# Layer-norm sums of y over the model tiles: from VectorE to GpSimd (two-layer streaming encoder, one core)

## Chip, cores and metric

One Trainium2 chip, one of its cores. The metric is the device time of one execution in microseconds (us). The engines are called PE (TensorE), DVE (VectorE), ACT (ScalarE), Pool (GpSimd) and SP (the queue that loads weights).

## What is computed

Two layers of a hybrid encoder over 576 tokens (512 of a prompt, 64 of a sample), model width 1024, hidden width 2816. Each layer has four layer norms, and these are what the change touches:

```
def layer_norm(x, g, b):
    mu = mean(x)                      # over the 1024 model channels
    var = mean(square(x - mu))
    return (x - mu) * rsqrt(var + 1e-5) * g + b

def encoder_layer(x, ...):
    x = layer_norm(ALPHA * x + 0.5 * swiglu(x, ffn1...), g[0], b[0])
    x = layer_norm(ALPHA * x + mixer(x), g[1], b[1])          # four head groups
    x = layer_norm(ALPHA * x + cross_attention(x, mem), g[2], b[2])
    x = layer_norm(ALPHA * x + 0.5 * swiglu(x, ffn2...), g[3], b[3])
```

## The kernel before

The activations stay in SBUF, channels on the partitions: `y` is 8 model tiles (n = 0 to 7) of 128 channels by 576 tokens. A layer norm works on two halves of 288 tokens (h = 0 and 1), so most of its instructions are 128x288. A hardware loop runs over the two layers; each layer has norm 0 (behind the first feed-forward part), norm 1 (behind the mixer), norm 2 (behind cross attention) and norm 3 (behind the second feed-forward part): eight norms, sixteen halves.

All matmuls are made in three passes of split operands (x_hi, x_lo, w_hi, w_lo). The weights come as 348 units of 128x1024 into a ring of three buffers. Pool splits each unit in two instructions, w_hi (L1829) and w_lo (L1831), in `unit`; PE waits for the split (`unit_there`), and Pool waits, before it splits a unit, until PE has begun the unit that frees the buffer.

The order of each engine's work is written out by hand; engines meet by counting semaphores. Around a norm it is this:

- PE, `down_last`: the tiles of the last down projection, half 0 (n = 0 to 7), then half 1, into two PSUM pairs D0 and D1 by turns. Behind the tiles (1,0) and (1,1) stands `stats(j, 0)`: it waits for `y_summed` and `stats_ready`, and averages the two sums over the partitions with a matmul each (L445).
- DVE, `add_down_norm`: `add(h, n)` (L1378) adds a tile from PSUM to `y`; `sum_y(h, n)` (L1390) adds `y[:, n]` to the running sum `s1` (scratch3); `variance` (L1396 to L1403) makes the variance from the two averages, and its L1398 squares the mean; then, for each tile, `centre` (L1406) subtracts the mean, `scale` (L1413) multiplies by 1/sigma, and `lo` (L1417) makes x_lo.
- ACT, `norm`: `square(n)` (L940) squares `y[:, n]` into one of two buffers (it waits until Pool has used that buffer), Ln and Exp make 1/sigma (L945, L946), and two copies per tile with gain and bias (L953) make x_hi and the new `y`.
- Pool, `norm_sums`: `squares_sum(j, 0)` adds the seven squares of half 0 to `s2` (scratch4, L1850), then two weight units are split, then `squares_sum(j, 1)`, then a third unit. Behind norm 3 both halves' sums stand one behind the other, and the units of the next layer after them.
- PE, `proj_first`: begins the next projection as the tiles of x_hi and x_lo come (`x_ready`, one per tile and half); it needs the first two units at its start and the third from tile 6 of half 0 on. Behind half 0 stands `stats(j, 1)`.

In DVE's order the sums of half 0 stand between the adds. Those of half 1 stand between `scale`, `centre` and `lo` of half 0; in norm 3 (`early=True`) they stand between the adds of half 1.

Of the kernel before, what the change touches and what calls it, by code (L numbers as in the profile page):

```python
# [25 lines left out]
ALU = mybir.AluOpType  # L26
# [58 lines left out]
    "pairA_full": 70, "pairA_free": 70, "pairB_full": 60, "pairB_free": 60, "pairD0_full": 175,  # L85
    "pairD0_free": 175, "pairD1_full": 173, "pairD1_free": 173, "x_hi_done": 64, "x_ready": 64,
    "h_hi_done": 54, "h_ready": 54, "sq_done": 64, "s2_added": 48, "var_done": 8, "rstd_done": 8,
    "ln_scaled": 64, "dve_step": 349, "act_step": 74, "stats_ready": 8, "y_summed": 8, "gw_split": 1,
    "conv": 2, "rows": 1, "rowexp": 2, "c.states": 2, "c.sq": 2, "a.probs": 12, "a.pv": 10, "b.turned": 4,
    "b.states": 2, "b.sq": 2, "x.probs": 10, "x.pv": 8, "xp_free": 1, "lam_ln": 1, "lam4": 1, "d.tanh": 2,  # L90
    "d.sqrt": 2, "d.out": 2, "rows_in": 1, "lf_ln": 1, "c.dT": 4, "c.rstd": 2, "c.out": 2, "a.nmax": 12,
    "a.exp": 12, "b.rstd": 2, "b.out": 2, "x.nmax": 10, "init": 0, "ysc": 20,
# [16 lines left out]
def build_program(nc, io, counts):  # L109
    made = {}  # L110
    with ExitStack() as ctx:
# [5 lines left out]
        def counted(name, pre=0):  # L117
            c = Count(sem(name), name, counts, pre)
            sem_list.append(c)
            return c  # L120
# [119 lines left out]
        s2_added = counted("s2_added")  # L240
        var_done = counted("var_done")
# [1029 lines left out]
        def _(dve):  # L1271
# [14 lines left out]
            with dve.Fori(0, DEPTH) as l:  # L1286
# [73 lines left out]
                def add_down_norm(j, label, early=False):  # L1360
# [21 lines left out]
                    def sum_y(h, n):  # L1382
                        if n:
                            if n == 1:
                                freed((label, h, 0))
                            else:
                                need(("sum", h, n - 1))
                            freed((label, h, n))
                            a = y[:, 0] if n == 1 else s1
                            i = v.tensor_tensor(half(s1, h), half(a, h), half(y[:, n], h), ALU.add)  # L1390
                            inc(i, E("y_summed")) if n == KT - 1 else mark(i, ("sum", h, n))

# [27 lines left out]
                    for n in range(KT):  # L1420
                        add(0, n)
                        if n:
                            sum_y(0, n - 1)
                    sum_y(0, KT - 1)
# [3 lines left out]
                    if early:  # L1428
                        for n in range(2, KT):
                            add(1, n)  # L1430
                            sum_y(1, n - 1)
                        sum_y(1, KT - 1)
# [11 lines left out]
                    for n in range(2, KT):  # L1444
                        scale(0, n)
                        if n + 1 < KT:
                            centre(0, n + 1)
                        if not early:
                            sum_y(1, n - 1)
                        lo(0, n - 1)  # L1450
                    lo(0, KT - 1)
                    if not early:
                        sum_y(1, KT - 1)
# [363 lines left out]
        def _(pool):  # L1817
            with pool.Fori(0, DEPTH) as l:
# [22 lines left out]
                def squares_sum(j, h):  # L1841

                    c = slice(h * HT, h * HT + HT)
                    for n in range(1, KT):

                        pool.wait_ge(sq_done.sem, sq_done.value(l, KT * (2 * j + h) + n + 1))
# [6 lines left out]
                def norm_sums(j, u):  # L1853

                    squares_sum(j, 0)
                    unit(u)
                    unit(u + 1)
                    squares_sum(j, 1)
                    unit(u + 2)
# [14 lines left out]
                squares_sum(3, 0)  # L1874
                squares_sum(3, 1)
# [236 lines left out]
```

## Time and profile before

| | |
|---|---|
| median of 3 runs | 2963.58 us (2953.4 to 2963.95) |
| the profiled execution, first to last instruction | 2967.5 us |
| PE busy | 2658.6 us (90%) |
| DVE busy | 1359.9 us (46%) |
| Pool busy | 1311.3 us (44%) |
| ACT busy | 596.0 us (20%) |
| mean granted PE clock | 0.933 of full speed |

The profile gives no time of the profiled execution beside its span; the span is 3.9 us above the median of the runs. Times inside the trace count from the start of the span. A row of a timeline has the start in us, the duration in us, the engine, the line and the operation; "x4" is four instructions that were merged, and the duration is then from the start of the first to the end of the last.

### The profile page before, as it was taken

What the parts mean: (1) busy time and instruction counts of PE and PEld (TensorE: products, weight loads), DVE (VectorE), ACT (ScalarE), POOL (GpSimd) and SP (SyncE); (2) the same over time, 40 slices, a digit from 0 to 9 for tenths busy, and PEclk for the clock granted to TensorE, in tenths of its full rate; (3) what the DMA queues carried; (4) which work ended last, traced back from release to release, by engine and by line L of the source; (5) the groups of instructions that cost most, each with busy time, mean ns of one, the idle gap of its engine ahead of it and who ended that gap; (6) DMA issues with size and microseconds to landing.
All of it is one profiled execution on the core that took longest, in us unless ns stands there. A gap on an engine that the chain in (4) does not pass through costs nothing.

```text
span 2967.5 us, 49276 instructions
## 1 busy us (share of the span) xinstructions
PE 2658.6 (90%) x18582; PEld 2493.6 (84%) x18582; DVE 1359.9 (46%) x1981; ACT 596.0 (20%) x1114; POOL 1311.3 (44%) x812
## 2 busy tenths in 40 slices
PE   5999997998986699999899999888988867999995
PEld 5999996876856599999799999887777656999994
DVE  2333337644547733333643333466355477333336
ACT  1000004321314420000220000243123154000003
POOL 3555554422315355555545555543122233655552
PEclk9999998988978799999999999988799787999997
DMA  5222221212111022222122222111021010222221
GB/s 205 79 85 78 84 83 42 68 36 75 51 43 66 30 72 85 79 84 83 59 80 85 78 85 83 66 51 57 29 82 69 32 52 22 93 82 81 85 78 39
DMA packets 61676, 208.77 MB, mean 70 GB/s; under 512 B 6776, under 2 KB 13944, under 8 KB 60280
## 3 DMA queue, kind: packets, MB, share of 16 engines
q1 hardware_dynamic: 52480, 187.66, 18.9%
q10 hardware_dynamic: 9080, 19.58, 1.8%
q8 instruction: 70, 1.15, 0.2%
q14 instruction: 46, 0.38, 0.0%
HBM read 198.81 MB, written 9.98 MB: 70 GB/s over the span
## 4 chain that ended last, share of the span: by engine, by line
PE 77%; DVE 13%; issue 5%; ACT 3%; ACTq 1%; DMA 1%; POOL 0%; DVEq 0%; POOLq 0%
PE pairA L311 23%; PE pairB L311 20%; PE pairD L311 20%; PE pairD L332 2%; PE pairD L514 2%; PE pairA L332 1%; PE pairD L516 1%; PE pairB L332 1%; DVE y L1413 1%; DVE y L1406 1%; DVE scratch L1390 1%; ACT y L953 1%; DMA y<-in_x 1%; DVE y L1378 1%; DVE scratch L1398 1%
## 5 line engine op out<-in xcount | busy, mean ns | idle before, releaser
L1829 POOL TENSOR_SCALAR w_hi<-w_raw 128x1024 fp32r<-128x1024 f32 x348 | 376.6, 1082 | 1429.1 <-PE pairA L311 444.2
L1831 POOL TENSOR_TENSOR w_lo<-w_raw,w_hi 128x1024 fp32r<-128x1024 f32 x348 | 840.7, 2416 | 29.0
L1339 DVE SCALAR_TENSOR_TENSOR y<-y,small,pairD 128x576 f32<-128x576 f32 x320 | 260.8, 815 | 621.2 <-PE pairD L311 621.2
L311 PE MATMUL pairA<-x_hi,w_hi 128*128 128x288 f32 x1728 | 373.7, 298 | 2.4 <-ACT pc L981 2.4
L311 PE MATMUL pairA<-x_lo,w_hi 128*128 128x288 f32 x1728 | 370.6, 296 | 0.0
L311 PE MATMUL pairA<-x_hi,w_lo 128*128 128x288 f32 x1728 | 370.2, 296 | 0.0
L311 PE MATMUL pairB<-x_hi,w_hi 128*128 128x288 f32 x1632 | 354.2, 299 | 15.6 <-DVE scratch L1318 12.4
L311 PE MATMUL pairD<-h_hi,w_hi 128*128 128x288 f32 x1472 | 325.9, 304 | 32.6 <-DVE y L1356 11.6
L311 PE MATMUL pairB<-x_lo,w_hi 128*128 128x288 f32 x1632 | 351.0, 297 | 0.0
L311 PE MATMUL pairB<-x_hi,w_lo 128*128 128x288 f32 x1632 | 350.8, 297 | 0.0
L311 PE MATMUL pairD<-h_lo,w_hi 128*128 128x288 f32 x1472 | 321.6, 301 | 0.0
L311 PE MATMUL pairD<-h_hi,w_lo 128*128 128x288 f32 x1472 | 321.3, 301 | 0.0
L925 ACT ACTIVATE h_hi<-scratch 128x576 fp32r<-128x576 f32 x88 | 60.4, 686 | 1120.3 <-DVE scratch L1318 1120.3
L311 PEld LDWEIGHTS pairA<-x_hi,w_hi 128*128 128x128 f32 x1728 | 279.4, 189 | 4.5 <-ACT pc L981 2.9
L311 PEld LDWEIGHTS pairB<-x_hi,w_hi 128*128 128x128 f32 x1632 | 265.3, 190 | 17.9 <-DVE scratch L1318 12.9
L311 PEld LDWEIGHTS pairA<-x_lo,w_hi 128*128 128x128 f32 x1728 | 279.2, 189 | 0.0
L311 PEld LDWEIGHTS pairA<-x_hi,w_lo 128*128 128x128 f32 x1728 | 279.0, 189 | 0.0
L311 PEld LDWEIGHTS pairD<-h_hi,w_hi 128*128 128x128 f32 x1472 | 243.9, 194 | 39.3 <-DVE y L1356 12.9
L311 PEld LDWEIGHTS pairB<-x_lo,w_hi 128*128 128x128 f32 x1632 | 264.9, 190 | 0.0
L311 PEld LDWEIGHTS pairB<-x_hi,w_lo 128*128 128x128 f32 x1632 | 264.5, 190 | 0.0
L1318 DVE SCALAR_TENSOR_TENSOR scratch<-scratch,pairB 128x576 f32<-128x576 f32 x88 | 66.4, 754 | 404.2 <-PE pairB L311 362.8
L311 PEld LDWEIGHTS pairD<-h_lo,w_hi 128*128 128x128 f32 x1472 | 244.0, 194 | 0.0
(348 smaller groups left out, 3730.5 us busy)
## 6 DMA issues: line engine op xcount, KB each, us to landing
w_raw<-in_stream SPq DMA_DIRECT2D x348, 512.0 KB, 3.3
y<-in_x ACTq DMA_DIRECT2D x2, 1152.0 KB, 19.5
out_ak<-pa ACTq DMA_DIRECT2D x2, 1152.0 KB, 5.4
out_y<-y SPq DMA_DIRECT2D x2, 1152.0 KB, 4.9
mem_hi<-mem_dram ACTq DMA_DIRECT2D x2, 1024.0 KB, 4.7
mem_lo<-mem_dram ACTq DMA_DIRECT2D x2, 1024.0 KB, 6.8
cst<-in_consts SPq DMA_DIRECT2D x1, 1740.0 KB, 13.2
tb_dram<-in_rel ACTq DMA_DIRECT2D x2, 768.0 KB
```

What stands on the lines that cost most here:

```text
L311: ins.append(mm(out[0:m, half, 0:n], wt, mv_[:, c:c + n], start=(start and i == 0), stop=(stop and i == 2)))
L332: ins.append(mm(out[:, h, 0:HT], wt[:, s, b], mv_[:, c], start=(start and i == 0), stop=(stop and i == 2)))
L514: i = mm(o[r, cols], lhs, dT[:, h, tok], start=True, stop=(t == 0))
L516: i = mm(o[r, cols], cs[r, p, st, HD:P] if den else cs[r, p, st, 0:HD], qw[r, p, tok], start=False, stop=True)
L925: f(h_hi[:, j % 2], hf[:, 0:TOK], ACT.Copy).then_inc(h_hi_done.sem, 1)
L953: i = f(dst[:, n, c], y[:, n, c], ACT.Identity, bias=prm[:, 32 + 8 * j + n:33 + 8 * j + n], scale=prm[:, 8 * j + n:8 * j + n + 1])
L1318: v.scalar_tensor_tensor(out=hf[:, 0:TOK].rearrange("p (a n) -> p a n", a=2), in0=sil[j % 2][:, 0:TOK].rearrange("p (a n) -> p a n", a=2), ...
L1339: v.scalar_tensor_tensor(out=y[:, n].rearrange("p (a n) -> p a n", a=2), in0=y[:, n].rearrange("p (a n) -> p a n", a=2), scalar=ysc, in1=p ...
L1378: v.scalar_tensor_tensor(out=half(y[:, n], h), in0=half(y[:, n], h), scalar=ysc, in1=DD[n % 2].t[:, h, 0:HT], op0=ALU.mult, op1=ALU.add)\
L1390: i = v.tensor_tensor(half(s1, h), half(a, h), half(y[:, n], h), ALU.add)
L1829: pool.tensor_scalar(w_hi[:, j], w_raw[:, j], 1.0, 0.0, ALU.mult, ALU.add).then_inc(unit_hi, 1)
L1831: pool.tensor_tensor(w_lo[:, j], w_raw[:, j], w_hi[:, j].bitcast(F32), ALU.subtract)\
```

## The change

In each half of each norm the seven additions that make the sum of y over the model tiles are taken out of DVE's order. Pool makes them, in `sums`, which stands in the place of `squares_sum`: for each n it adds first `y[:, n]` to s1, then the square to s2. Pool waits for DVE's add of the tile by the PSUM pair's `free` count, and for its own addition before by the new count `y_added`. `dve_step` counts 48 fewer steps per layer. Nothing else is moved.

```
 def add_down_norm(j, label, early=False):          # DVE
-                    def sum_y(h, n):
-                        if n:
-                            if n == 1:
-                                freed((label, h, 0))
-                            else:
-                                need(("sum", h, n - 1))
-                            freed((label, h, n))
-                            a = y[:, 0] if n == 1 else s1
-                            i = v.tensor_tensor(half(s1, h), half(a, h), half(y[:, n], h), ALU.add)
-                            inc(i, E("y_summed")) if n == KT - 1 else mark(i, ("sum", h, n))
...
                     for n in range(KT):
                         add(0, n)
-                        if n:
-                            sum_y(0, n - 1)
-                    sum_y(0, KT - 1)
                     add(1, 0)
                     add(1, 1)
                     variance(0)
                     if early:
                         for n in range(2, KT):
                             add(1, n)
-                            sum_y(1, n - 1)
-                        sum_y(1, KT - 1)
...
                         scale(0, n)
                         if n + 1 < KT:
                             centre(0, n + 1)
-                        if not early:
-                            sum_y(1, n - 1)
                         lo(0, n - 1)
                     lo(0, KT - 1)
-                    if not early:
-                        sum_y(1, KT - 1)
                     variance(1)
```

```
-                def squares_sum(j, h):                      # Pool
+                def sums(j, h):
                     c = slice(h * HT, h * HT + HT)
+                    label = [("ffn", 0), ("mix", 3), ("cross", 0), ("ffn", 1)][j]
+                    freed_of(pool, l, (label, h, 0))
                     for n in range(1, KT):
+                        freed_of(pool, l, (label, h, n))
+                        if n > 1:
+                            pool.wait_ge(y_added.sem, y_added.value(l, y_added.n))
+                        a = y[:, 0] if n == 1 else s1
+                        inc(pool.tensor_tensor(s1[:, c], a[:, c], y[:, n, c], ALU.add),
+                            E("y_summed") if n == KT - 1 else y_added)
                         pool.wait_ge(sq_done.sem, sq_done.value(l, KT * (2 * j + h) + n + 1))
                         if n > 1:
                             pool.wait_ge(s2_added.sem, s2_added.value(l, s2_added.n))
                         a = sil[0] if n == 1 else s2
                         inc(pool.tensor_tensor(s2[:, c], a[:, c], sil[n % 2][:, c], ALU.add),
                             stats_ready if n == KT - 1 else s2_added)
```

How it stands in the order of the engines. First Pool, from the first sum of a norm on (scratch3 is s1, scratch4 is s2, scratch0 and scratch1 hold the squares), before:

```order
L1850 TENSOR_TENSOR scratch4<-scratch0,scratch1 128x288 [waits sq_done]
L1846 REGISTER_ALU
L1848 ISA [waits sq_done]
L1850 TENSOR_TENSOR scratch4<-scratch4,scratch0 128x288 [waits s2_added]
L1848 REGISTER_ALU [waits sq_done]
L1850 TENSOR_TENSOR scratch4<-scratch4,scratch1 128x288 [waits s2_added]
```

and in the changed kernel:

```order
L865 ISA [waits pairD0_free]
L1833 TENSOR_TENSOR scratch3<-y 128x288 [waits pairD1_free]
L1835 ISA
L1839 TENSOR_TENSOR scratch4<-scratch0,scratch1 128x288 [waits sq_done]
L865 REGISTER_ALU
L1831 ISA [waits pairD0_free]
L1833 TENSOR_TENSOR scratch3<-scratch3,y 128x288 [waits y_added]
L1835 REGISTER_ALU
L1839 TENSOR_TENSOR scratch4<-scratch4,scratch0 128x288 [waits s2_added,sq_done]
```

Pool has fourteen additions in each half where it had seven, an addition to s1 ahead of each addition to s2; the weight units behind them keep their places.

Then DVE, behind the adds of half 1, where x_lo of half 0 is made (scratch2 is the mean, scratch5 is 1/sigma), before:

```order
L1413 TENSOR_TENSOR y<-y,scratch5 128x288 [waits dve_step]
L1406 TENSOR_TENSOR y<-y,scratch2 128x288
L1374 REGISTER_ALU
L1390 TENSOR_TENSOR scratch3<-scratch3,y 128x288 [waits pairD0_free,dve_step]
L1416 REGISTER_ALU
L1417 TENSOR_TENSOR x_lo<-y,x_hi 128x288 [waits x_hi_done]
```

and in the changed kernel:

```order
L1403 TENSOR_TENSOR y<-y,scratch5 128x288 [waits dve_step]
L1396 TENSOR_TENSOR y<-y,scratch2 128x288
L1406 REGISTER_ALU
L1407 TENSOR_TENSOR x_lo<-y,x_hi 128x288 [waits x_hi_done]
```

One instruction of four per tile is gone from DVE here; the order of the others is the same.

## Rows read from the trace of the kernel before

**Rows 1.** The page's busy times of each engine and instruction counts.

```profile
PE 2658.6 (90%) x18582; PEld 2493.6 (84%) x18582; DVE 1359.9 (46%) x1981; ACT 596.0 (20%) x1114; POOL 1311.3 (44%) x812
```

**Rows 2.** Windows of the eight norms: first norm; sum of all (length, busy us by engine).

```profile
447.00:505.00 58.00, 42.81 (x228) 38.10 (x229) 48.53 (x92) 27.41 (x54) 22.48 (x20) 0.79 0.08 28
...
sum 440.00, PE 305.75 PEld 268.97 DVE 370.78 ACT 213.22 POOL 169.91; mean PE 38.22 PEld 33.62 DVE 46.35 ACT 26.65 POOL 21.24
```

**Rows 3.** Chain that ended last, inside 455 to 464 us (start, us, what).

```profile
460.13 0.77 PE pairD L445 x2
...
461.42 1.92 DVE scratch L1398
```

**Rows 4.** Groups of instructions on DVE: the additions that the change moves.

```profile
L1390 DVE TENSOR_TENSOR scratch<-scratch,y 128x288 f32<-128x288 f32 x96 | 68.7, 715 | 1.2
...
L1390 DVE TENSOR_TENSOR scratch<-y 128x288 f32<-128x288 f32 x16 | 10.7, 671 | 0.0
```

**Rows 5.** Timeline of DVE, half 0 of norm 0, layer 0.

```profile
450.17 0.51 DVE L1378 SCALAR_TENSOR_TENSOR y<-y,small,pairD 128x288 f32<-128x288 f32 x1 [0.68 <-PE pairD L332]
...
453.89 0.50 DVE L1378 SCALAR_TENSOR_TENSOR y<-y,small,pairD 128x288 f32<-128x288 f32 x1
454.32 0.82 DVE L1390 TENSOR_TENSOR scratch<-scratch,y 128x288 f32<-128x288 f32 x1
455.07 0.50 DVE L1378 SCALAR_TENSOR_TENSOR y<-y,small,pairD 128x288 f32<-128x288 f32 x1
...
457.75 1.91 DVE L1390 TENSOR_TENSOR scratch<-scratch,y 128x288 f32<-128x288 f32 x2
```

**Rows 6.** Timeline of Pool, norm 0 of layer 0: last square of half 0, units, half 1.

```profile
458.54 0.79 POOL L1850 TENSOR_TENSOR scratch<-scratch 128x288 f32<-128x288 f32 x1 [0.39 <-ACT scratch L940]
459.31 1.25 POOL L1829 TENSOR_SCALAR w_hi<-w_raw 128x1024 fp32r<-128x1024 f32 x1
460.64 2.37 POOL L1831 TENSOR_TENSOR w_lo<-w_raw,w_hi 128x1024 fp32r<-128x1024 f32 x1
...
468.89 1.01 POOL L1850 TENSOR_TENSOR scratch<-scratch 128x288 f32<-128x288 f32 x1
```

**Rows 7.** Timeline of Pool at the start, with DVE idle.

```profile
5.76 2.34 POOL L1831 TENSOR_TENSOR w_lo<-w_raw,w_hi 128x1024 fp32r<-128x1024 f32 x1
8.07 1.04 POOL L1829 TENSOR_SCALAR w_hi<-w_raw 128x1024 fp32r<-128x1024 f32 x1
```

**Rows 8.** Timeline of DVE, same norm, while x_lo of half 0 is made.

```profile
475.43 0.45 DVE L1406 TENSOR_TENSOR y<-y,scratch 128x288 f32<-128x288 f32 x1
475.80 1.05 DVE L1390 TENSOR_TENSOR scratch<-scratch,y 128x288 f32<-128x288 f32 x1
...
480.90 2.59 DVE L1417 TENSOR_TENSOR x_lo<-y,x_hi 128x288 fp32r<-128x288 f32 x1
...
488.02 0.46 DVE L1417 TENSOR_TENSOR x_lo<-y,x_hi 128x288 fp32r<-128x288 f32 x1 [0.48 <-ACT y L953]
```

**Rows 9.** Timeline of Pool, same stretch.

```profile
475.70 3.75 POOL L1850 TENSOR_TENSOR scratch<-scratch 128x288 f32<-128x288 f32 x4 [1.99 <-ACT scratch L940]
479.42 1.25 POOL L1829 TENSOR_SCALAR w_hi<-w_raw 128x1024 fp32r<-128x1024 f32 x1
480.75 2.42 POOL L1831 TENSOR_TENSOR w_lo<-w_raw,w_hi 128x1024 fp32r<-128x1024 f32 x1
```

**Rows 10.** Timeline of DVE and Pool, half 0 of norm 2, layer 0.

```profile
999.43 0.51 DVE L1378 SCALAR_TENSOR_TENSOR y<-y,small,pairD 128x288 f32<-128x288 f32 x1 [0.42 <-PE pairD L332]
...
1006.50 0.79 POOL L1850 TENSOR_TENSOR scratch<-scratch 128x288 f32<-128x288 f32 x1 [0.17 <-ACT scratch L940]
```

**Rows 11.** Timeline of PE and DVE, norm 3 of layer 0.

```profile
1480.45 0.61 PE L332 MATMUL pairA<-x_hi,w_hi 128*128 128x288 f32 x1 [6.22 <-DVE x_lo L1417]
...
1490.51 0.46 DVE L1417 TENSOR_TENSOR x_lo<-y,x_hi 128x288 fp32r<-128x288 f32 x1 [0.65 <-ACT y L953]
```

**Rows 12.** Timeline of Pool and DVE, norm 3 of layer 1 (the last).

```profile
2934.28 5.68 POOL L1850 TENSOR_TENSOR scratch<-scratch 128x288 f32<-128x288 f32 x6 [2.78 <-ACT scratch L940]
...
2942.97 0.45 DVE L1406 TENSOR_TENSOR y<-y,scratch 128x288 f32<-128x288 f32 x1
```

More of the change, by code:

```diff
@@ L84 @@
 COUNTS = {
[L85 to L92, printed above, removed]
+    "pairA_full": 70, "pairA_free": 70, "pairB_full": 60, "pairB_free": 60, "pairD0_full": 175, "pairD0_free": 175,
+    "pairD1_full": 173, "pairD1_free": 173, "x_hi_done": 64, "x_ready": 64, "h_hi_done": 54, "h_ready": 54,
+    "sq_done": 64, "s2_added": 48, "y_added": 48, "var_done": 8, "rstd_done": 8, "ln_scaled": 64, "dve_step": 301,
+    "act_step": 74, "stats_ready": 8, "y_summed": 8, "gw_split": 1, "conv": 2, "rows": 1, "rowexp": 2,
+    "c.states": 2, "c.sq": 2, "a.probs": 12, "a.pv": 10, "b.turned": 4, "b.states": 2, "b.sq": 2, "x.probs": 10,
+    "x.pv": 8, "xp_free": 1, "lam_ln": 1, "lam4": 1, "d.tanh": 2, "d.sqrt": 2, "d.out": 2, "rows_in": 1, "lf_ln": 1,
+    "c.dT": 4, "c.rstd": 2, "c.out": 2, "a.nmax": 12, "a.exp": 12, "b.rstd": 2, "b.out": 2, "x.nmax": 10, "init": 0,
+    "ysc": 20,
 }
@@ L240, in build_program @@
         s2_added = counted("s2_added")
+        y_added = counted("y_added")
         var_done = counted("var_done")
@@ L1853, in norm_sums @@
                 def norm_sums(j, u):
-                    squares_sum(j, 0)
+                    sums(j, 0)
                     unit(u)
                     unit(u + 1)
-                    squares_sum(j, 1)
+                    sums(j, 1)
                     unit(u + 2)
@@ L1872, in _ @@
                 units(FFN2_AT + 3, UNITS)
-                squares_sum(3, 0)
-                squares_sum(3, 1)
+                sums(3, 0)
+                sums(3, 1)
         @block.sync
```

## The prediction

> **What bounds the kernel now.** I read the page's busy times first: PE is busy for 90% of the span, DVE for 46%, Pool for 44% [rows 1]. Nearly all of the 2967.5 us is PE's, and the change does not touch PE's work; it can only move the waits of PE at the norms. Next the windows of the eight norms: in 440 us PE is busy for 306 and DVE for 371 of them, Pool for 170 [rows 2]. So at a norm DVE is the busiest engine, and that is where a change of this kind has its place. Then the chain of waits inside such a window: from DVE's sum to PE's averaging matmuls (L445), to DVE's L1398, which takes 1.92 us [rows 3]. Both engines that the change touches, DVE and Pool, stand on the way to the averages, because PE waits for the sum of y and for the sum of squares.
>
> Last the timelines, to see what sets the pace. In half 0 DVE does an add and a sum per tile, 1.18 us from one add to the next (453.89, 455.07) [rows 5]; Pool makes one addition per tile and is idle between them. DVE's last sum ends at 459.66 [rows 5], Pool's last square at 459.33 [rows 6]: the two are level, and PE begins the averages at 460.13 [rows 3].
>
> **What the two engines do to each other.** An addition of 128x288 takes DVE 0.45 us, and the next one starts 0.37 us behind it (475.43, 475.80). While Pool adds, the same kind of instruction takes DVE 1.05 us; behind Pool's w_lo it takes 2.59 us [rows 8]. Four Pool additions take 3.75 us, a step of (3.75 - 0.80) / 3 = 0.98 us [rows 9], and DVE completes one instruction in each. DVE's instructions with an operand in PSUM, the adds, keep their 0.50 us [rows 5]. So each Pool addition holds up one DVE instruction that reads two tiles of SBUF, and adding one costs DVE about as much as DVE saves by giving one away. What the rows show agrees with the Trainium skill, "SBUF — State Buffer", section "Who interferes with whom": the port pair that DVE and GpSimd share is an exclusive lock. The same skill speaks against the change in "Perfetto Trace Analysis", section "Optimizing Scalar/DVE Operations": since the two engines share an SBUF read port, moving operations between them might not help.
>
> **The price of a Pool addition.** Alone it is 0.79 to 0.80 us [rows 6]. How closely two stand that do not wait for each other no row of additions shows. Bounds: instructions without such a wait overlap by 0.03 us when DVE is idle (5.76 + 2.34 = 8.10, next start 8.07) [rows 7], which gives a step of 0.77 us; the step in the runs of squares is 0.98 us [rows 9, 12]. In half 0 the new order alternates two independent sums and DVE has only PSUM adds, so I take 0.77; where DVE makes x_lo beside it I take 0.97 (a Pool instruction that DVE holds up is 0.2 us longer: w_hi 1.25 against 1.04) [rows 6, 7].
>
> **Half 0 of norms 0 to 2 (six times).** Removed from DVE: 7 sums. They were under 1.2 us per tile together with the add; without them DVE only waits for PE. Added to Pool: 7 additions. Pool can begin when add(0,1) is done, at 450.17 + 0.51 = 450.68, plus 0.08 (the gap from w_hi's end, 460.56, to w_lo's start) [rows 5, 6]. Fourteen additions end 13 x 0.77 + 0.80 = 10.81 us later, at 461.57. Before, Pool ended at 459.33: 2.24 us later. In norm 2 of layer 0 the same sum gives 999.94 + 0.08 + 10.81 = 1010.83 against 1007.29, 3.5 us [rows 10], because the tiles came faster there; the other four, worked out in the same way, give 2.2, 2.4, 2.4 and 2.4. Together 15.1 us.
>
> What is queued behind the sums on Pool: the split of the next unit. Before, w_lo ran from 460.64 to 463.01, and L1398, which squares the mean, waited for it and ended 0.3 us behind it (461.42 + 1.92) [rows 3, 6]. L1398 falls behind w_lo again: with Pool's end called T, w_lo runs from T + 1.09, and L1398 would start at T + 0.05 + 0.79 + 0.50 = T + 1.34. So the end of the variance moves with Pool's end, less 0.2 because w_hi is no longer held up by DVE's sums: 15.1 - 1.2 = **13.9 us**.
>
> **Half 1 of the same norms.** Now seen from the variance. Pool's sums began at 468.89 behind a unit [rows 6] and ended at 475.70 + 3.75 = 479.45, with idle time in which it waited for squares [rows 9]. Fourteen additions at 0.97 fill that idle time and end at 468.89 + 13.6 = 482.5, 3 us later, and the split behind them ends 3.2 us later (486.3 against 483.17). DVE, behind its first x_lo, has 18 instructions where it had 25. About ten go beside Pool's additions at 0.97, two behind w_hi and w_lo, and the last six at 0.37 with ACT's copies between; the last x_lo ends at about 489.7 where it ended at 488.48 [rows 8]. The seven instructions that DVE gave away are paid for by seven more hold-ups. PE then takes the last tiles, and I count **1.1 us** for each of the six norms (1.0 to 1.5), 6.6 us.
>
> **Norm 3.** Here both halves' sums stand behind each other on Pool, and in layer 0 two units of the next layer stand behind them, for which PE waits. Half 0 costs T = 1463.9, 1.9 us late. In half 1 DVE saves its sums and begins `centre` 0.6 us earlier, but Pool's last addition comes at T + 14 = 1478 where it came at 1472.3; two splits (7.5 us) put PE's start at 1485.6 instead of 1480.45, and DVE, which is held up once by each, ends its last x_lo at 1494.4 instead of 1490.97 [rows 11]: **3.4 us**. In the last norm there is no split. Pool's last addition ended at 2934.28 + 5.68 = 2939.96, and DVE's fourth `centre` at 2943.42 [rows 12]; Pool's would now end at 2945.7, with DVE's fourth `centre` held until 2946.0: **2.6 us**, which goes straight to the end.
>
> **Sum.** 13.9 + 6.6 + 3.4 + 2.6 = 26.5 us. The profiled span would be 2994.0; against the median of the runs, which is 3.9 us lower, 2990.1 us, 0.9% slower. Costed at nothing: the feed-forward loops, where Pool has only its units; the 0.5 us by which adds come earlier, since PE waits for the averages anyway.
>
> **Rivals.** About 0.5% (14.8 us) is what a measurement of this kernel can tell from no change.
>
> *Pool at 0.97 per addition everywhere* (0.13). For it: all rows of consecutive additions show it [rows 9, 12]. Against it: there each waits for the one before and DVE is beside them. It adds 13 x 0.2 = 2.6 us in each of eight first halves, 21 us: 3011.
>
> *DVE's L1398 gets ahead of w_lo* (0.05). It is 0.25 us late for that by my count; should it get there, each of six norms gives back T + 3.74 - (T + 1.80) = 1.9 us, 11.6 in all: 2978.5, at the edge of no change.
>
> *A hold-up costs both engines the whole of the other's instruction* (0.04). Then a pair of contending additions takes 0.80 + 0.45 = 1.25 us, not 0.97. Some 11 such pairs in each of eight norms are 0.28 x 88 = 25 us: 3015. The step of 0.98 speaks against it [rows 9]. [...]
>
> *Faster: the relief of DVE decides* (0.03). DVE loses 79.4 us of busy time in 112 instructions [rows 4], and it is the busiest engine of the windows [rows 2]. If Pool's additions were free, each would give 0.37 us, 41 us in all: 2922. It decides from the point at which Pool's two additions take less than the 1.18 us of DVE's pair, 0.59 each, and leave DVE alone; rows 6 and 8 speak against both.
>
> *Hidden in part* (0.10): Pool's delay is taken up by waits that are there anyway (PE for the tiles of down, ACT for the copies), and half of the sum is left: about 2977.
>
> The rest (0.65) is my forecast with its own errors: 2981 to 3001, where the upper end has PE at its lower clock for longer after the longer waits (in rows 11 a matmul of 0.61 us stands behind a wait; I know no number for more of them).
>
> **Numbers.** The likeliest case gives 2990. The range goes from 2977 (half of the sum hidden) to 3012 (0.97 everywhere). Slower by over 0.5%, that is above 2978.4: 0.65 + 0.13 + 0.04 and part of the two cases at the edge, 0.87. Within 0.5%: 0.10. Faster: 0.03.
>
> **What would show it.** Right: in half 0 Pool's fourteen additions without idle time between them at 0.77 us; PE's wait ahead of L445 grown by about 2 us; L1398 still near 1.9 us; beside x_lo, DVE's `centre`, `scale` and `lo` at 1.05 us in a longer row; the stretch from the last additions of norm 3 to PE's start 5 us longer in layer 0. Wrong: a step of 0.97 in half 0; or Pool idle between additions, which would put the pace back at PE and DVE; or x_lo done earlier than before relative to the variance, which would mean that the hold-ups do not grow with Pool's work.

## The result, and the profile after

The changed kernel takes 2992.51 us (median of 4 runs, 2991.03 to 2998.28); the kernel before took 2963.09 us beside it (4 runs, 2953.4 to 2963.95). The ratio is 1.0106, with an interval of 1.0078 to 1.0133: 29.4 us slower by the medians, where 26.5 were forecast. The profiled execution of the changed kernel took 2991.03 us, with a span of 2988.9 us. From here on "after" is the changed kernel; its lines lie some numbers away from those of before (L1378 is now L1379, L1396 is L1386, L1398 is L1388, L1403 is L1393, L1406 is L1396, L1413 is L1403, L1417 is L1407; Pool's additions of y are L1833, those of squares L1839).

The page of after, busy time by engine, to be read against [rows 1]; then the windows of the eight norms, as in [rows 2]:

```profile
PE 2658.2 (89%) x18582; PEld 2494.2 (83%) x18582; DVE 1324.2 (44%) x1869; ACT 594.6 (20%) x1114; POOL 1404.9 (47%) x924
```

```profile
437.70:495.70 58.00, 38.65 (x197) 34.10 (x198) 42.01 (x67) 23.96 (x48) 34.77 (x34) 0.79 0.09 28
...
sum 447.00, PE 287.40 PEld 255.39 DVE 316.76 ACT 185.54 POOL 264.00; mean PE 35.93 PEld 31.92 DVE 39.60 ACT 23.19 POOL 33.00
```

PE's busy time is the same to 0.4 us: the loss is in its waits. DVE lost 112 instructions, which had taken 79.4 us [rows 4], but its busy time fell only from 1359.9 to 1324.2 us, by 35.7. Pool gained 93.6 us for 112 additions, 0.84 us each. The groups of instructions on DVE and Pool in after show where most of DVE's other 44 us went (busy us, mean ns, then idle time ahead):

```profile
L1403 DVE TENSOR_TENSOR y<-y,scratch 128x288 f32<-128x288 f32 x128 | 97.9, 766 | 3.5 <-ACT scratch L947 3.5
L1396 DVE TENSOR_TENSOR y<-y,scratch 128x288 f32<-128x288 f32 x128 | 83.7, 661 | 0.0
L1407 DVE TENSOR_TENSOR x_lo<-y,x_hi 128x288 fp32r<-128x288 f32 x128 | 82.1, 641 | 14.7 <-ACT y L954 12.2
...
L1839 POOL TENSOR_TENSOR scratch<-scratch 128x288 f32<-128x288 f32 x112 | 99.2, 886 | 0.2
L1833 POOL TENSOR_TENSOR scratch<-scratch,y 128x288 f32<-128x288 f32 x96 | 85.7, 893 | 6.2 <-DVE y L1379 6.2
```

In the trace of before the same three groups of DVE, `scale`, `centre` and `lo`, take 80.7, 79.9 and 69.2 us (632, 631 and 540 ns each). They were not edited, and they take 33.9 us more.

**Half 0 of norm 0.** Pool's timeline in after, to be read against [rows 6]:

```profile
441.58 0.80 POOL L1833 TENSOR_TENSOR scratch<-y 128x288 f32<-128x288 f32 x1 [8.03 <-DVE y L1379]
442.33 0.81 POOL L1839 TENSOR_TENSOR scratch<-scratch 128x288 f32<-128x288 f32 x1
443.10 0.81 POOL L1833 TENSOR_TENSOR scratch<-scratch,y 128x288 f32<-128x288 f32 x1
...
451.46 0.80 POOL L1839 TENSOR_TENSOR scratch<-scratch 128x288 f32<-128x288 f32 x1
452.22 1.05 POOL L1810 TENSOR_SCALAR w_hi<-w_raw 128x1024 fp32r<-128x1024 f32 x1
453.36 2.36 POOL L1812 TENSOR_TENSOR w_lo<-w_raw,w_hi 128x1024 fp32r<-128x1024 f32 x1
458.92 1.04 POOL L1810 TENSOR_SCALAR w_hi<-w_raw 128x1024 fp32r<-128x1024 f32 x1 [3.20 <-PE pairD L333]
```

Fourteen additions run without idle time between them from 441.58 to 452.26: a step of (451.46 - 441.58) / 13 = 0.76 us. DVE's timeline and the first row of PE behind its wait, to be read against [rows 5] and [rows 3]:

```profile
448.61 0.51 DVE L1379 SCALAR_TENSOR_TENSOR y<-y,small,pairD 128x288 f32<-128x288 f32 x1 [0.35 <-PE pairD L333]
453.29 0.46 DVE L1386 COPY scratch<-pairD 128x288 f32<-128x288 f32 x1 [4.16 <-PE pairD L446]
453.78 2.25 DVE L1388 TENSOR_TENSOR scratch<-scratch 128x288 f32<-128x288 f32 x1
```

```profile
452.50 1.47 PE L446 MATMUL pairD<-scratch,cst 128*128 128x288 f32 x4 [3.93 <-POOL scratch L1839]
```

and the same row in before:

```profile
460.13 1.24 PE L445 MATMUL pairD<-scratch,cst 128*128 128x288 f32 x4 [1.18 <-DVE y L1378]
```

PE now waits 3.93 us ahead of the averages, for Pool, where it waited 1.18 us; and its averages take 1.47 us where they took 1.24. Over the eight norms this wait was 1.18 to 1.20 us each and is now 3.83 to 4.84. In the list of waits of after this is a group of its own (us in total, times, longest):

```profile
PE pairD L446 <- POOL scratch L1839: 34.9, 8, 4.8
```

**Half 1 of norm 0.** Pool, and DVE beside it, to be read against [rows 9] and [rows 8]:

```profile
462.46 1.00 POOL L1833 TENSOR_TENSOR scratch<-y 128x288 f32<-128x288 f32 x1
463.42 1.02 POOL L1839 TENSOR_TENSOR scratch<-scratch 128x288 f32<-128x288 f32 x1
...
475.07 1.02 POOL L1839 TENSOR_TENSOR scratch<-scratch 128x288 f32<-128x288 f32 x1
476.06 1.25 POOL L1810 TENSOR_SCALAR w_hi<-w_raw 128x1024 fp32r<-128x1024 f32 x1
477.39 2.44 POOL L1812 TENSOR_TENSOR w_lo<-w_raw,w_hi 128x1024 fp32r<-128x1024 f32 x1
```

```profile
465.65 1.05 DVE L1403 TENSOR_TENSOR y<-y,scratch 128x288 f32<-128x288 f32 x1
466.62 1.04 DVE L1396 TENSOR_TENSOR y<-y,scratch 128x288 f32<-128x288 f32 x1
467.59 1.04 DVE L1407 TENSOR_TENSOR x_lo<-y,x_hi 128x288 fp32r<-128x288 f32 x1
...
477.54 2.61 DVE L1403 TENSOR_TENSOR y<-y,scratch 128x288 f32<-128x288 f32 x1
480.07 0.44 DVE L1396 TENSOR_TENSOR y<-y,scratch 128x288 f32<-128x288 f32 x1
...
482.47 0.46 DVE L1407 TENSOR_TENSOR x_lo<-y,x_hi 128x288 fp32r<-128x288 f32 x1 [0.65 <-ACT y L954]
```

Here the step is 0.97 us ((475.07 - 462.46) / 13), and DVE completes one instruction of 1.05 us in each. A pair that contends takes 0.97 us, as before [rows 9]. The Trainium skill, "SBUF — State Buffer", section "Who interferes with whom", says that a DVE instruction with two SBUF inputs contends with a GpSimd instruction that reads SBUF. The trace agrees: 1.05 us instead of 0.45 on DVE, 1.00 instead of 0.80 on Pool. If each were held up for the whole of the other's instruction, a pair would take 0.80 + 0.45 = 1.25 us; the 0.97 measured rules that out.

**A table by stretch.** The time of one execution moves by 10 us and more for a reason that shows in the kernel before as well (last section), so I read most of what follows from stretches of the norms. Stretch A of a norm goes from the first addition of its tiles (L1378) to the start of the variance of half 0 (L1403); stretch B from there to DVE's copy of the averages of half 1 (L1396). Both are sums over the eight norms, from the timelines. A and B together are 325.3 us in before (116.4 and 208.9). What lies behind half 1's averages up to the last x_lo is 100.7 or 100.8 us in every kernel, and the other stretches between norms, without the mixers and with the 4.8 us behind the last x_lo, 1284.6 to 1286.9. "Mixers" is the time from the last x_lo of norm 0 to the first addition of norm 1, in layer 0 and in layer 1.

| kernel | A | B | A + B | mixers | median us | before beside it | ratio (interval) |
|---|---|---|---|---|---|---|---|
| before | 0 | 0 | 0 | 399.0, 408.9 | | | |
| after | +16.6 | +16.6 | +33.2 | 405.9, 397.6 | 2992.51 | 2963.09 | 1.0106 (1.0078 to 1.0133) |
| e8, after again | +17.3 | +17.2 | +34.5 | 398.2, 395.4 | 2991.30 | 2963.79 | 1.0111 (1.0078 to 1.0145) |
| e1, half 0 only | +15.7 | +6.0 | +21.7 | 409.5, 407.6 | 2996.30 | 2966.05 | 1.0102 (1.0070 to 1.0134) |
| e9, e1 again | +15.5 | +7.8 | +23.3 | 408.3, 407.9 | 2995.50 | 2963.79 | 1.0101 (1.0073 to 1.0129) |
| e2, half 1 only | -2.2 | +17.2 | +15.0 | 409.4, 399.2 | 2989.39 | 2966.05 | 1.0087 (1.0057 to 1.0118) |
| e3, sums left out | -11.6 | -10.8 | -22.4 | 407.7, 398.1 | 2946.50 | 2966.05 | 0.9937 (0.9919 to 0.9954) |
| e4, before + Pool's | +27.5 | +27.3 | +54.8 | 402.0, 407.9 | 3026.27 | 2966.05 | 1.0208 (1.0180 to 1.0236) |
| e5, square from PSUM | -11.5 | +5.5 | -6.0 | 394.8, 404.7 | 2960.79 | 2959.58 | 0.9997 (0.9976 to 1.0019) |
| e6, the same on after | +8.5 | +27.1 | +35.6 | 395.5, 399.9 | 2995.61 | 2959.58 | 1.0135 (1.0108 to 1.0161) |
| e7, after, PE busy | +14.9 | +15.5 | +30.4 | 396.8, 406.3 | 2995.42 | 2959.58 | 1.0126 (1.0100 to 1.0151) |
| e10, PE averages | -1.1 | -18.3 | -19.5 | 403.1, 407.2 | 2953.69 | 2963.79 | 0.9961 (0.9946 to 0.9976) |
| e11, e10 + e5 | -11.2 | -15.5 | -26.7 | 408.8, 403.0 | 2947.56 | 2963.79 | 0.9947 (0.9924 to 0.9969) |

The profiled spans of before and after differ by 21.4 us only: 33.2 in the norms, less 9.3 because after came to its first norm sooner (439.70 against 448.97), less 4.4 in the mixers, and 1.8 elsewhere. Each stretch is read from one profile per kernel. The two profiles of after differ by 1.3 us in A + B, those of e1 by 1.6, so a difference below 2 us means little.

### The profile page after: what moved, and what is told of

The parts are those of the page before. It is cut to its first block, busy times and chain, and to the rows that moved or that the text cites. A ratio compares the mean times of both kernels' runs of the same rounds, so it can differ in the third digit from the quotient of the medians.

```text
span 2988.9 us, 49364 instructions
## 1 busy us (share of the span) xinstructions
PE 2658.2 (89%) x18582; PEld 2494.2 (83%) x18582; DVE 1324.2 (44%) x1869; ACT 594.6 (20%) x1114; POOL 1404.9 (47%) x924
## 4 chain that ended last, share of the span: by engine, by line
PE 77%; DVE 12%; issue 5%; ACT 2%; ACTq 1%; POOL 1%; DMA 1%; DVEq 0%; POOLq 0%
PE pairA L312 23%; PE pairB L312 20%; PE pairD L312 19%; PE pairD L333 2%; DVE y L1403 2%; PE pairD L515 2%; PE pairD L517 1%; PE pairA L333 1%; DVE y L1396 1%; PE pairB L333 1%; DMA y<-in_x 1%; ACT y L954 1%; DVE x_lo L1407 1%; DVE h_lo L1451 1%; PE pairA L816 1%
## 5 line engine op out<-in xcount | busy, mean ns | idle before, releaser
L312 PE MATMUL pairB<-x_hi,w_hi 128*128 128x288 f32 x1632 | 353.6, 299 | 17.0 <-DVE scratch L1319 13.9
L312 PE MATMUL pairD<-h_hi,w_hi 128*128 128x288 f32 x1472 | 323.6, 302 | 31.9 <-DVE y L1357 11.5
## 6 DMA issues: line engine op xcount, KB each, us to landing
y<-in_x ACTq DMA_DIRECT2D x2, 1152.0 KB, 19.5
```

Of the source, the lines that this page charges most:

```text
L312: ins.append(mm(out[0:m, half, 0:n], wt, mv_[:, c:c + n], start=(start and i == 0), stop=(stop and i == 2)))
```

## The experiments

**One half at a time.** e1 gives Pool the sums of half 0 only, e2 those of half 1 only. e1's edit, in the helper of Pool that now does both sums (in e2 the condition is h == 1, and DVE keeps the sums of half 0); DVE's calls of the moved half go:

```
 for n in range(1, KT):
+    if h == 0:
+        freed_of(pool, l, (label, h, n))
+        if n > 1:
+            pool.wait_ge(y_added.sem, y_added.value(l, y_added.n))
+        a = y[:, 0] if n == 1 else s1
+        inc(pool.tensor_tensor(s1[:, c], a[:, c], y[:, n, c], ALU.add),
+            E("y_summed") if n == KT - 1 else y_added)
```

> Only the sums of half 0 are made by Pool; those of half 1 stay with DVE. Measured in the trace by two stretches of each norm: A from the first add to the end of the variance of half 0, B from there to the averages of half 1. Between before and the changed kernel A grew by 16.6 us and B by 16.6 us, summed over the eight norms. If the two halves cost by themselves: A grows by 16 to 17 us, B stays within 3 us of before, median near 2963 + 16 = 2979 us. Rival, that B grows because PE waits longer in half 0 and then has its lower clock: B grows by 8 us or more here as well, median 2987 or more.

> Only the sums of half 1 are made by Pool; those of half 0 stay with DVE. If the halves cost by themselves: A stays within 2 us of before, B grows by 14 to 19 us, median near 2980 us. Rival, that half 1 costs only because Pool comes late out of half 0: B grows by 6 us or less, median 2970 or less.

In the stretches the halves separate cleanly: half 0 alone makes A 15.7 us longer (16.6 in after), half 1 alone makes B 17.2 us longer (16.6 in after) and leaves A at -2.2. So the two stretches grow alike, where my sum had the second at half of the first. e1 missed in another place: B should have stayed within 3 us of before if the cost of half 0 ended at the variance, or have grown by 8 or more; it grew by 6.0, and by 7.8 when run again as e9. Half 0's delay thus leaves a part behind the variance. By A + B half 0 alone costs 21.7 and 23.3 us and half 1 alone 15.0, together more than the 33.2 of both: the costs overlap and don't simply add. The medians missed too: 2979 and 2980 us were expected, 2996.30 and 2989.39 measured. A + B accounts for 21.7 and 15.0 of the 30 and 23 us by which they lie above before.

> The kernel with the sums of half 0 alone on Pool once more. Its median was as far above before as the changed kernel's, though its stretches A + B grew by 21.7 us, not 33.2; its profile had both mixers long (409 and 408 us). If that was chance, A + B is again 19 to 24 us above before and the mixers vary freely; if this kernel forces the long mixer, both are long again.

> The changed kernel once more, beside the next one, for a second profile of it. In the mixer of each layer all profiles so far show one of two lengths about 9 us apart (397 to 400 us, or 406 to 409 us, one 402), without a difference in its code; the changed kernel showed 406 and 398. If the norms alone carry the change, the stretches A + B are again 33 us above before, within 3 us, whatever the mixer does.

The medians of e1 and e9 are as high as after's although the norms cost some 10 us less: both mixers were at the long end in both profiles (409.5 and 407.6, 408.3 and 407.9), where after and e8 had none above 405.9. e8 is after once more, with its norms at +34.5 us and its ratio at 1.0111. The profiled execution was the slowest of the four in e1 and in e9 (3000.08 and 3000.83), so it shows more of the long mixers than the median does. Whether moving half 0 alone makes them long, or it fell so twice, is open.

**The two sides of the trade.** In e3 DVE makes only the last of seven additions of y in each half: six of them are left out, so that s1 is y[0] + y[7]. In e4 DVE keeps all its sums and Pool makes seven more, of the same tiles, into a tile that nobody reads. e3 doesn't compute the layer norm; it is for the time alone.

```
-if n:
-    if n == 1: freed((label, h, 0))
-    else: need(("sum", h, n - 1))
+if n == KT - 1:
+    freed((label, h, 0))
...
-    i = v.tensor_tensor(half(s1, h), half(a, h), half(y[:, n], h), ALU.add)
+    i = v.tensor_tensor(half(s1, h), half(y[:, 0], h), half(y[:, n], h), ALU.add)
```

```
 for n in range(1, KT):
+    freed_of(pool, l, (label, h, n))
+    if n > 1:
+        pool.wait_ge(y_added.sem, y_added.value(l, y_added.n))
+    a = y[:, 0] if n == 1 else qw[:, 1]
+    inc(pool.tensor_tensor(qw[:, 1, c], a[:, c], y[:, n, c], ALU.add), y_added)
```

> The kernel before with six of the seven additions of the sum of y in each half left out (only y[7] is added to y[0]), by both engines: the relief of DVE by itself, with nothing added to Pool. My theory: A shrinks by about 1.8 us per norm (the adds then follow PE, and Pool's squares the adds), 14 us in all, B by 2.2 to 3 us per norm, about 20 us, median near 2930 us. Rival, that DVE's sums lay beside other waits and their removal is worth nothing: A and B each within 4 us of before, median 2955 or more.

> The kernel before with all of DVE's sums in place, and Pool making the same seven additions of y per half a second time into a tile that nothing reads: the burden by itself. My theory: A grows by 17 to 20 us over the eight norms, B by 2.1 us of the changed kernel plus the 7 x 0.37 us that DVE keeps, 4.7 us per norm, 37 us in all; median near 3017 us. Together with the run without the sums this should add up to the changed kernel. Rival, that Pool's additions cost only what they delay PE's averages: B grows by 5 us or less, median near 2985 us.

Taking (most of) the sums from DVE is worth 22.4 us of the norms (ratio 0.9937); laying seven additions more on Pool costs 54.8 (ratio 1.0208). Their sum, +32.4, is the 33.2 of after to within 1 us, though e3 lacks six additions per half and not seven. So the relief of DVE is real, and the additions on Pool cost more than twice that. Both sizes were expected otherwise: for e3 14 us in A and about 20 in B (11.6 and 10.8 measured; 2930 us expected, 2946.50 measured), for e4 17 to 20 in A and 37 in B (27.5 and 27.3; 3017 us expected, 3026.27 measured).

**What the variance is worth.** L1398 squares the mean with both operands in SBUF and is held up behind w_lo. With one operand left in PSUM it need not be. e5 makes this edit in before, e6 in after.

```
-i = v.tensor_copy(half(mu, h), D0.t[:, 0, 0:HT])
+step(v.tensor_copy(half(mu, h), D0.t[:, 0, 0:HT]))
+i = v.tensor_tensor(half(rs, h), D0.t[:, 0, 0:HT], half(mu, h), ALU.mult)
...
-step(v.tensor_tensor(half(rs, h), half(mu, h), half(mu, h), ALU.mult))
```

> The kernel before, but the square of the mean in half 0 reads one of its two operands from PSUM (the averages), so that it does not read two tiles of SBUF. My theory, that this instruction (1.9 us in six norms, 0.75 in the two norms 3) waits for Pool's w_lo: it takes 0.46 us, the stretch A shrinks by 1.4 us in each of six norms and 0.3 in two, 9 us in all, the stretch B stays within 2 us; median near 2957 us against 2966. Rival, that what stands behind it (PE's next tile, centre) is bound elsewhere: the instruction gets shorter, A + B shrinks by less than 3 us.

> The same edit in the changed kernel, where the square of the mean takes 1.67 to 2.25 us in six norms. If the late w_lo behind Pool's longer sums is what moves the variance: it takes 0.46 us, A shrinks by 1.2 to 1.8 us in six norms, about 8 us in all, and stays some 8 us above before (Pool's fourteen additions); median near 2985 us. Rival: A unchanged because PE's averages end later anyway.

The timeline of DVE in e6, norm 1 of layer 0:

```profile
917.17 0.46 DVE L1386 COPY scratch<-pairD 128x288 f32<-128x288 f32 x1 [4.72 <-PE pairD L446]
917.66 0.46 DVE L1387 TENSOR_TENSOR scratch<-pairD,scratch 128x288 f32<-128x288 f32 x1
918.25 0.46 DVE L1392 TENSOR_TENSOR scratch<-pairD,scratch 128x288 f32<-128x288 f32 x1
918.74 0.71 DVE L1393 TENSOR_SCALAR scratch<-scratch 128x288 f32<-128x288 f32 x1
```

The square takes 0.46 us where L1398 took 1.9, with w_lo running beside it. A shrinks by 11.5 us in before and by 8.1 (16.6 less 8.5) in after. But B grows: by 5.5 us in e5, where it was expected to stay within 2, and in e6 by 10.4 over after's, more than A gave. The times show no gain: e5's ratio is 0.9997, though the 6.0 us that A + B lost would lie inside its interval, and e6's median is 2995.61 us where 2985 was expected. With the end of Pool's last addition of half 0 called T, in norm 1 of layer 0 the variance of e6 begins at T + 2.9 instead of T + 4.4, but the second unit's split only at T + 5.3 instead of T + 5.8, because it waits for PE to finish with the tiles between, at PE's lower clock; and the copy of half 1's averages comes at T + 32.75 instead of T + 32.9. In the six norms 0 to 2 that copy comes at T + 34.2 on average in e6 and at T + 34.0 in after: nothing is gained. From here the end of half 1 is counted from **Pool's end T**, not from the variance: what lies between is PE's tiles, a split, fourteen additions, another split and the last x_lo, one behind the other.

**PE's clock.** In after the granted clock behind the averages of norm 0 is 0.58; in before it is 1.00 in the same place. (From the averages to 2.5 us behind the variance it is 0.50 to 0.81 in all eight norms of after, and 1.00 in seven of before.) Windows of after and of before (length, busy us of the five engines, PEclk, DMA share, GB/s):

```profile
452.30:459.00 6.70, 5.44 (x20) 4.48 (x21) 4.75 (x8) 0.99 (x2) 3.42 (x3) 0.58 0.25 78
```

```profile
458.80:465.40 6.60, 3.90 (x23) 2.93 (x21) 5.96 (x10) 1.85 (x4) 4.16 (x4) 1.00 0.18 57
```

That is the lower of its two levels (1.2 and 2.4 GHz) for most of 6.7 us, behind a wait of 3.93 us in which PE did nothing. e7 is after with PE kept at work through that wait at norms 0 and 3: 24 products more, into a PSUM tile that is overwritten before anyone reads it.

```
+if label[0] == "ffn":
+    for _ in range(24):
+        mm(A.t[:, 0, 0:HT], w_hi[:, u % RING, 0], h_hi[:, 0, 0:HT],
+           start=True, stop=True)
 stats(j, 0)
```

> The changed kernel, with 24 matmuls of 128x288 whose result nothing reads (3.1 us at full clock) put ahead of PE's wait for the sums of half 0, in norms 0 and 3 of each layer. In the changed kernel the granted clock is 0.60 to 0.69 in the stretch behind that wait, where it was 1.00 before; the averages then start DVE's copy 1.6 us behind Pool's last addition where it is 0.8 at full clock, and the second unit's split and with it Pool's sums of half 1 start 0.8 us later in three of six norms. My theory, that PE's idle wait costs the clock: in those four norms the granted clock behind the averages is near 1.0, DVE's copy comes 0.8 us behind Pool's end, and A + B shrinks by 0.7 to 1.5 us per norm, 3 to 6 us in all; the norms 1 and 2 stay as they are. Rival, that the clock falls there for another reason: clock and stretches of norms 0 and 3 unchanged within 0.3 us each.

The window behind the averages in e7, and two rows of its timelines:

```profile
461.10:468.00 6.90, 4.73 (x27) 3.90 (x28) 5.60 (x8) 0.98 (x2) 4.46 (x4) 1.00 0.20 76
```

```profile
462.18 0.46 DVE L1390 COPY scratch<-pairD 128x288 f32<-128x288 f32 x1 [5.14 <-PE pairD L450]
...
465.54 0.31 DVE L1397 TENSOR_SCALAR scratch<-scratch 128x288 f32<-128x288 f32 x1
```

```profile
466.96 1.04 POOL L1814 TENSOR_SCALAR w_hi<-w_raw 128x1024 fp32r<-128x1024 f32 x1 [2.35 <-PE pairD L333]
```

The clock stays at 1.00 (0.85 in norm 0 of layer 1), and the second split starts 466.96 - 465.54 = 1.42 us behind the variance, as it did in before; in after it was 458.92 - 456.65 = 2.27 (the variance of norm 0 begins at 456.65). That start alone proves little, as it varies between executions: e8, in which nothing keeps PE busy, has 1.41 in norm 0 too, and 2.27 in norm 0 of layer 1. Over the four norms that were edited, A + B is 13.5 us over before instead of 16.4 (16.9 in e8), and 16.9 in the other four, as in after. That is 2.8 us back, just under the 3 to 6 that the clock theory gave: the clock behind the first wait has a share, but a small one, and the medians (2995.42 and 2992.51) can't tell it. e7 says nothing of the clock further on: while x_lo of half 0 is made it is 0.56 in norm 0 of e7 as well.

**Another way to relieve DVE.** If Pool costs more than DVE saves, PE may be the better helper: its averaging matmul can add up over y itself. In e10, on the kernel before, DVE makes no sums of y for half 1, and PE makes eight averaging products of the y tiles, accumulated in PSUM, for the one of s1: two behind each of four tiles of half 0 in the projection, all eight ahead of the averages at norm 3. e11 is e10 with e5's edit.

```
+def y_average(j, n):
+    read_done((label, 1, n))
+    mm(D0.t[:, 0, 0:HT], avg, y[:, n, HT:2 * HT], start=(n == 0), stop=(n == KT - 1))
...
+if h == 0 and k < 4 and second_stats is not None:
+    y_average(second_stats, 2 * k)
+    y_average(second_stats, 2 * k + 1)
...
-mm(out[:, 0, 0:HT], avg, s1[:, c], start=True, stop=True)
-sum_y(1, n - 1)
```

> A version made from what the runs showed: the kernel before, with half 1's sum of y made by neither DVE nor Pool: PE averages the eight tiles of y itself into the bank of D0 that is free then, eight fp32 matmuls of 128x288 between the first tiles of the next projection, where it waits for x_lo (in norm 3 ahead of the averages of half 1). DVE loses 7 instructions per norm in the stretch B and Pool gets none. Expected from the run with six sums left out: B shrinks by 1.3 us per norm, about 10 us in all, or more where PE keeps its clock; A unchanged within 2 us; median near 0.3% below before. Rival: the eight matmuls (some 3 to 5 us) are on PE's path behind the last x_lo, B grows by 1 us or more per norm.

> The same with the square of the mean read from PSUM in half 0, which alone shrank A by 11.5 us and gave 5.5 us of it back in B. Expected: A shrinks by 9 to 11 us, B by 5 to 10 us, median near 0.5% below before. Rival: A shrinks and B gives it back, the median as in the run before.

PE's added rows in norm 0 (four records are two products):

```profile
473.94 1.95 PE L340 MATMUL pairD<-y,cst 128*128 128x288 f32 x4
...
480.04 1.13 PE L340 MATMUL pairD<-y,cst 128*128 128x288 f32 x4
```

B falls by 18.3 us, and the kernel is faster than before, ratio 0.9961 (0.9946 to 0.9976). PE, the busiest engine of the page, is busy for 23 us more (2681.5 against 2658.6), and yet the time falls, because at the norms PE had been waiting. DVE's relief is not all of it. B shrinks more than in e3 (10.8 us), and more than the 10 us expected. Up to the last x_lo of half 0 it gives 13.2 us, where e3, six sums short, gives 11.4. Behind that x_lo, in PE's last tiles, it gives another 5.1, where e3 gives nothing (+0.6). There PE's clock is higher. Windows of PE's last tiles in norm 2 of layer 1, before and e10:

```profile
2499.40:2506.10 6.70, 6.70 (x34) 6.47 (x34) 2.40 (x7) 1.69 (x4) 0.00 (x0) 0.66 0.12 46
2488.20:2492.70 4.50, 4.45 (x31) 4.00 (x30) 1.72 (x5) 1.98 (x4) 0.00 (x0) 1.00 0.39 120
```

While x_lo is made (from 2.5 us behind the variance to the last x_lo) the granted clock is 0.77 to 0.96 in the eight norms of e10, 0.61 to 0.73 in before and 0.57 to 0.72 in after. So PE's added products fill its waits, and with them the clock stays up; that they are the cause is likely but wasn't tried apart from the relief of DVE. With the square of the mean from PSUM the ratio is 0.9947 (0.9924 to 0.9969), 0.5% below before; the two versions' intervals overlap, so that the second edit's share isn't shown by the times. A shrinks by 11.2 us, as expected, and B by 15.5, where 5 to 10 were. e11 computes all that the reference asks for and beats both kernels.

## Why the prediction was right, and where its sum was off

The time (2990 forecast, 2992.51 measured) and the sign are right, and so is the mechanism: Pool becomes the last to deliver ahead of the averages, and its additions hold DVE up. Term by term, against A + B of after:

- **Half 0 of norms 0 to 2**: 13.9 us forecast. A grew by 1.98, 1.90, 2.21, 2.06, 2.08 and 2.06, together 12.3. Its parts hold: a step of 0.76 (0.77 taken), fourteen additions in 10.68 us (10.81), no idle time between them. Of the 1.6 us too much, 0.9 are a misreading: in norm 2 I started Pool behind the row at 999.43, the third add; the second ends at 999.01. With it the sum gives 2.6 us for that norm instead of 3.5, and Pool's end moved by 2.44 (2.1 to 2.4 in every one of the six). L1388 fell behind w_lo again, but took 2.25, 1.87 or 1.67 us where I had written near 1.9; in norm 0 it began 0.42 us behind w_lo's start. PE's wait ahead of L446 grew by 2.7 us there, not by 2: counted from the first add, the averages start 1.6 us later, and PE's tiles ahead of them end 1.1 us sooner.
- **Half 1 of the same norms**: 6.6 us forecast, 12.86 measured (2.84, 1.85, 3.15, 1.40, 2.33, 1.29). **This is the term that was mis-sized.** The count on Pool was right: 13.6 us for fourteen additions at 0.97. Two things were wrong. I started them where they had started, 4.95 us behind the variance; in after they start at 5.8 in norms 0 and 2 of layer 0 and norm 1 of layer 1, since PE was slow with the tiles that the second split waits for (norm 2 had 5.5 in before already). So the last x_lo of half 0 came 1.74, 1.06, 1.76, 1.54, 2.42 and 1.72 us later, relative to the variance, where I had 1.2. And behind the last x_lo PE's tiles were slower in layer 0: in norm 0 the copy of the averages comes 3.87 us behind it instead of 2.76, at a granted clock of 0.65 where it had been 0.92 (windows below); in norms 1 and 2 it comes 0.8 and 1.4 us later. In layer 1, where the clock there was as low in before (0.65 to 0.68), it comes no later in this profile. "PE at its lower clock for longer" stood in the prediction as the upper end only, at nothing in the sum. The 6.3 us divide in the trace: the last x_lo comes 10.2 us later in all (7.2 forecast), of which 1.9 go with Pool's later start, and what follows it 2.6 later (0.6 earlier was forecast, 1.1 less 1.2 for each norm). The second profile of after has 10.3 and 3.4. e7 shows that the clock behind the first wait accounts for 2.8 us in four norms and not for all of the excess; no run changes the clock at the end of after alone.
- **Norm 3 of layer 0**: 3.4 us forecast, 4.8 measured (2.83 and 1.99). Relative to the start of the norm (1464.64 against 1451.70, 12.94 later) every step is later than forecast: the variance comes 2.8 us later (1.9 forecast), the first `centre` begins 1.3 us later (0.6 earlier was forecast), Pool's last addition ends 7.0 us later (5.7 forecast), and the first split starts only 1.71 us behind it, a gap that I hadn't counted. The last x_lo comes 1508.74 - 12.94 - 1490.97 = 4.8 us later, and PE begins the next layer 8.6 us later (5.15 forecast).
- **The last norm**: 2.6 us forecast, 3.3 measured (1.51 and 1.75).

12.28 + 12.86 + 4.82 + 3.26 = 33.2 us, where the sum had 26.5. One error of 1.6 us too much and three of 6.3, 1.4 and 0.7 too little. That the time came out 2.5 us from the forecast is luck in part: the norms cost 33.2 us and the medians differ by 29.4. Both profiles of after are some 9 us shorter ahead of the first norm, which the forecast knew nothing of; the profiled span, with its shorter mixers as well, hides 11.8 of the 33.2.

The windows of PE's last tiles ahead of the averages of half 1, after and before:

```profile
480.90:485.50 4.60, 4.56 (x24) 4.56 (x25) 1.27 (x3) 1.54 (x3) 0.00 (x0) 0.65 0.35 114
```

```profile
486.00:490.00 4.00, 4.00 (x28) 3.76 (x27) 2.37 (x7) 1.66 (x3) 0.00 (x0) 0.92 0.00 0
```

And the two rows of norm 3, layer 0, on Pool:

```profile
1491.23 1.00 POOL L1839 TENSOR_TENSOR scratch<-scratch 128x288 f32<-128x288 f32 x1
1493.94 1.36 POOL L1810 TENSOR_SCALAR w_hi<-w_raw 128x1024 fp32r<-128x1024 f32 x1 [1.71 <-issue]
```

The rivals. *0.97 everywhere*: out, 0.76 in half 0. *L1398 ahead of w_lo*: out, it fell behind in norms 0 to 2. *Full hold-up of both engines*: out, the contending step is still 0.97. *Hidden in part*: out, the norms cost more than the whole sum; e1's B shows that the delay is passed on and not absorbed. *Relief of DVE decides*: e3 shows that the relief is there, 22.4 us for twelve additions per norm, or 22.4 / 96 = 0.23 us each where I had bounded it by 0.37, but e4 shows what stands against it. The prediction's weighing was right in kind: DVE gave away 79.4 us of busy time, and its other instructions became 43.7 us longer.

## What to carry to other kernels

Moving vector work from DVE to Pool is two trades in one: price what DVE gains and what Pool's longer chain costs by an experiment each (leave the work out; do it twice), because here they were -22 and +55 us. When an engine must deliver a sum before a matmul of averages, count from the end of the last engine to deliver, and through all that is queued behind it (splits, tiles, further sums), not from the next visible step: a step made shorter inside that chain, as the square of the mean, shortened its stretch by 11 us, lengthened the next by 5.5 and moved the time by nothing that could be measured. And an engine that bounds the kernel by its busy time may still be the right place for work that fills its own waits; look at its granted clock too, since here it rose with that work.

## What the runs showed that I had not expected

**A stretch of the mixer flips by about 10 us.** The same part of the program, 160 to 180 us behind the end of norm 0 of its layer, runs at a granted clock of 1.00 in layer 0 and of 0.56 in layer 1 of one execution of before, with PE busy all the time in both:

```profile
663.84:683.84 20.00, 20.00 (x132) 14.46 (x132) 8.81 (x8) 0.74 (x1) 3.44 (x2) 1.00 0.08 27
2119.15:2139.15 20.00, 20.00 (x82) 11.25 (x82) 0.42 (x1) 0.00 (x0) 0.00 (x0) 0.56 0.00 0
```

132 matmuls against 82 in 20 us. Over the profiles a mixer takes 394.8 to 409.5 us, and there are two in an execution; single runs of before lie 10.6 us apart in the first set (2953.4 to 2963.95) and 25 over all sets (2949.59 to 2974.54). What sets it isn't known. It is why the medians of single edits don't add up here while the stretches do.

**The start.** Both executions of after reached their first norm at 439.70 and 439.28 us, all others at 448.2 to 449.8. The change has no code there; e6 and e7 contain it too and have 448.56 and 449.05. The difference isn't at the very start: it builds up through the whole first feed-forward part, where PE is busy all the time at a granted clock of 1.00 in both, but faster in after. Windows of before and after:

```profile
160.00:200.00 40.00, 40.00 (x303) 40.00 (x302) 13.38 (x14) 2.67 (x4) 21.81 (x13) 1.00 0.24 79
160.00:200.00 40.00, 40.00 (x310) 40.00 (x309) 14.10 (x16) 2.67 (x4) 21.55 (x13) 1.00 0.27 92
```

That is 310 matmuls where there were 303, in both profiles of after (e8 has 310 as well) and in no other kernel's; the other three feed-forward parts run at the pace of before. What sets it stays unexplained, and it is worth as much as a third of the effect.

**An operand in PSUM keeps DVE out of the hold-up.** The square of the mean took 0.46 us beside w_lo with one operand in PSUM, and 1.67 to 2.25 with both in SBUF.
